# Projection stage: the second normalised rows return from memory by quarters and are turned by VectorE, in place of TensorE's transposes

**Profile.** One profiled execution on the slowest core, in us unless ns is written; L12 is line 12 of the kernel. 1 busy time (PEld: TensorE's weight loads), 2 busy tenths in 40 slices (PEclk: granted clock), 3 DMA queues, 4 the chain that ended last, 5 costly groups with the idle time before them and its releaser, 6 DMA issues. The chain is left out here.

```text
span 2972.8 us, 31554 instructions
## 1 busy us (share of the span) xinstructions
PE 2756.4 (93%) x9158; PEld 1323.8 (45%) x9158; DVE 1590.4 (53%) x2573; ACT 697.4 (23%) x1222; POOL 1103.6 (37%) x1151
## 2 busy tenths in 40 slices
PE   7999999899999899899559999999999999999990
PEld 2345445455555354445224444444444444444440
DVE  4477267678877478787623333334343333334335
ACT  2444353466666111111100000000000000000005
POOL 2002001100000123232346655666565665655664
PEclk9999999999999999999779999999999999999995
DMA  8531000400000311211078698986978788899646
GB/s 339 179 117 47 25 25 8 159 12 12 12 12 5 147 56 64 86 64 57 22 243 266 187 314 255 288 263 178 279 216 267 197 234 249 274 292 302 171 101 254
DMA packets 189230, 466.53 MB, mean 157 GB/s; under 512 B 21850, under 2 KB 46746, under 8 KB 187738
## 3 DMA queue, kind: packets, MB, share of 16 engines
q1 hardware_dynamic: 137466, 311.95, 29.4%
q0 software_dynamic: 51680, 153.50, 21.3%
HBM read 361.44 MB, written 99.75 MB: 155 GB/s over the span
## 5 line engine op out<-in xcount | busy, mean ns | idle before, releaser
L1683 PE MATMUL ex_pH<-ex_wi,ex_xT 128*128 x2096 | 945.1, 594 | 13.7 <-DVE ex_xT L1596 12.4
L1538 POOL DMA_INDIRECT ex_xg<-s_u,ex_gidx x536 | 599.6, 1119 | 165.5 <-issue 160.2
L1683 PEld LDWEIGHTS ex_pH<-ex_wi,ex_xT 128*128 128x128 f32 x2096 | 388.7, 191 | 454.9 <-issue 454.9
L1700 PE MATMUL ex_pY<-ex_wo,ex_hT 128*128 x1040 | 467.5, 592 | 0.0
L1596 DVE STREAM_TRANSPOSE ex_xT<-ex_xg 128x1024 f32<-128x1024 f32 x132 | 164.2, 1244 | 358.2 <-DMA ex_xg<-s_u,ex_gidx 358.1
L1700 PEld LDWEIGHTS ex_pY<-ex_wo,ex_hT 128*128 128x128 f32 x1040 | 197.6, 190 | 248.7 <-issue 248.7
L1557 POOL DMA_INDIRECT s_acc<-ex_y,ex_sidx x130 | 211.9, 1630 | 187.1 <-DVE ex_y L1634 121.7
L1634 DVE SCALAR_TENSOR_TENSOR ex_y<-ex_pY,ex_wgt,ex_G 128x1024 f32<-128x1024 f32 x130 | 166.9, 1284 | 184.9 <-PE ex_pY L1700 164.7
L1585 ACT ACTIVATE ex_hT<-ex_pG 128x256 f32<-128x256 f32 x130 | 49.9, 384 | 869.5 <-PE ex_pG L1670 862.8
L638 PE MATMUL fr_pF<-fr_uT,fr_wf 128*128 128x512 f32 x512 | 224.9, 595 | 1.3 <-ACT fr_uT L332 1.3
L1600 DVE TENSOR_TENSOR ex_h<-ex_silu,ex_pH 128x256 f32<-128x256 f32 x131 | 54.7, 418 | 309.1 <-ACT ex_silu L1576 303.9
(11 more groups left out here) (276 smaller groups left out, 3166.8 us busy)
## 6 DMA issues: line engine op xcount, KB each, us to landing
ex_wi<-in_w_exp_in SPq DMA_DIRECT2D x64, 2048.0 KB
ex_wo<-in_w_exp_out SPq DMA_DIRECT2D x64, 1024.0 KB
fr_wq<-in_w_ada SPq DMA_DIRECT2D x32, 512.0 KB, 4.8
ex_xg<-s_u,ex_gidx POOLq DMA_INDIRECT x536
fr_wf<-in_w_in SPq DMA_DIRECT2D x16, 512.0 KB, 5.6
mx_x<-in_x SPq DMA_DIRECT2D x16, 512.0 KB
s_u<-v SPq DMA_DIRECT2D x16, 512.0 KB, 2.8
s_acc<-mx_x SPq DMA_DIRECT2D x16, 512.0 KB, 2.7
```

The source lines that it names most:

```text
L1538: nc.gpsimd.indirect_dma_start(xg[:, u, g, :], None, u2_q, bass.IndirectOffsetOnAxis(ap=gidx[:, u, g:g + 1].bitcast(U32), axis=0)).then_in ...
L1683: m = nc.tensor.matmul(pH[:], xT[:, u, k, :], wi[:, bass.ds(slot, 1), k, :].rearrange("p a f -> p (a f)"), start=(k == 0), stop=(k == KD - 1))
L1700: m = nc.tensor.matmul(pY[:, h, :], hT[:, c, :], wo[:, bass.ds(slot, 1), c, h * 512:(h + 1) * 512].rearrange("p a d -> p (a d)"), start=(c ...
```

**Old kernel.**

- time, median of 3 runs: 2974.78 us (2974.44 to 2975.02)
- the profiled execution: 2974.65 us, span 2972.8 us
- TensorE matmuls, whole span: 2756.4 us busy (93%)
- 1300 to 1340 us, within this stage: TensorE 40.00 us busy, VectorE 30.69, ScalarE 6.20, GpSimd 14.79; granted clock 1.00
- 1212 to 1216 us (round 8): TensorE 1.01 of 4.00 us busy, granted clock 1.00
- 1216 to 1220 us: TensorE 3.12 of 4.00 us busy, granted clock 0.57
- L1391, the transposes, 128 of them: 18.1 us busy
- L1182, ScalarE's copy of them, 16: 16.4 us busy, 1024 ns each
- store of x to `acc_d` (s_acc<-mx_x), 512 KB: 2.7 us median to landing
- issue of one such transfer by SyncE (L1102, L1133, L1136): 0.32 to 0.33 us
- L1596, VectorE's turn of 128x1024 in the experts' stage: 1244 ns each

**Computes.**

```python
def encoder_layer(x, c, p):
    ...
    u = ln_plain(x) * (1.0 + scale1) + shift1
    x = ln_affine(DN_ALPHA * x + gate1 * mixer(u, p), p['ln1_g'], p['ln1_b'])
    u = ln_plain(x) * (1.0 + scale2) + shift2
    x = ln_affine(DN_ALPHA * x + gate2 * moe(u, p), p['ln2_g'], p['ln2_b'])

def moe(u, p):
    ...
    scores = jax.nn.sigmoid((xt @ p['w_router']).astype(jnp.float32))
    ...   # the best 4 of 8 groups, then the best 6 of 64 experts, and their weights
    routed = routed_experts(xt, idx, w, p['w_exp_in'], p['w_exp_out'])
    shared = swiglu(xt, p['w_sh_in'], p['w_sh_out'])
    return (routed + shared).reshape(B, S, D)
```

**Patch.**

`u` is no longer transposed by TensorE and copied by ScalarE. After its store to memory has landed, four transfers bring it back into `uq`, each with 256 of the features; the four quarters of a tile's rows lie on the partitions such that VectorE's transpose of 32x32 blocks gives `uT`, with the features in another order. The weights `w_router` and `w_sh_in` are put into that order ahead of the run, as `w_exp_in` was already. `ut` has one buffer instead of two. VectorE's turn of tile i + 1 stands within the choice of experts for tile i, and tile 0's stands in round 1, after the addition of the recurrent half. TensorE's wait for `z_ready` moves to the shared expert's output matmuls.

```diff
-        attT, stg, ut = keep[0], ..., keep[2][:].rearrange("p (s n) d -> p s (n d)", s=2)
+        attT, stg, ut = keep[0], ..., keep[2][:].rearrange("p (s n) d -> p s (n d)", s=2)[:, 0, :]
+        uq = keep[2][:].rearrange("p (s n) d -> p s (n d)", s=2)[:, 1, :].rearrange("p (g f) -> p g f", g=4)
...
@@ SyncE
                     sp.wait_ge(u2_ready, i + 1)
-                    sp.dma_start(u2_d[i * P:(i + 1) * P, :], ut[:, i % 2, :]).then_inc(u2_stored[i % 2], 16)
+                    sp.dma_start(u2_d[i * P:(i + 1) * P, :], ut).then_inc(u2_stored, 16)
+                    sp.wait_ge(u2_stored, 16 * (i + 1))
+                    if i:
+                        sp.wait_ge(ut_turned, i)
+                    for q in range(4):
+                        sp.dma_start(uq[32 * q:32 * q + 32, :, :], u2_d[i * P:(i + 1) * P, q * 256:(q + 1) * 256].rearrange("(g j) f -> j g f", g=4)).then_inc(uq_in, 16)
...
@@ ScalarE
-                act.wait_ge(ut_mm, i)
-                if i > 1:
-                    act.wait_ge(log_mm, i - 1)
-                nc.scalar.activation(uT, pU[:].rearrange("p a (k t) -> p (a k) t", t=P), ACT.Copy).then_inc(ut_copied, 1)
...
@@ VectorE
+            def turn(i):
+                dve.wait_ge(uq_in, 64 * (i + 1))
+                if i:
+                    dve.wait_ge(log_mm, i)
+                nc.vector.transpose(uT.rearrange("p k (g j) -> p g k j", g=4), uq.rearrange("p g (k i) -> p g k i", i=32)).then_inc(ut_turned, 1)
...
                 step(nc.vector.tensor_tensor(ch[:].rearrange("p (g e) -> p g e", e=8), ch[:].rearrange("p (g e) -> p g e", e=8),
                                              gm[:].unsqueeze(2).to_broadcast([P, N_GRP, 8]), ALU.add))
+                if i + 1 < NT:
+
+                    turn(i + 1)
                 passed(dve, apart)
...
+                if i == 1:
+                    turn(0)
                 if 1 <= i <= NT:
                     gate(i - 1)
...
@@ TensorE
-                if 1 <= i <= NT:
-                    pe.wait_ge(u2_ready, i)
-                    if i > 1:
-                        pe.wait_ge(z_ready, i - 1)
-                    for k in range(KD):
-                        m = nc.tensor.transpose(pU[:, k // 4, (k % 4) * P:(k % 4 + 1) * P], ut[:, (i - 1) % 2, k * P:(k + 1) * P], ident)
-                    m.then_inc(ut_mm, 1)
...
-                    pe.wait_ge(ut_copied, i)
+                    pe.wait_ge(ut_turned, i)
...
                     pe.wait_ge(ht_copied, i)
+                    if i > 1:
+                        pe.wait_ge(z_ready, i - 1)
                     pe.wait_ge(wso_folded, FC * ((i - 1) // KT + 1))
```

More of the change, by code:

```diff
@@ L1041, in mixing @@
         rb, ln, iota, tokf = sb("mx_rb", [P, N_EXP]), sb("mx_ln", [P, 2, D]), sb("mx_iota", [P, N_EXP]), sb("mx_tokf", [P, 1])
-        attT, stg, ut = keep[0], keep[1][:].rearrange("p b g t -> p b (g t)"), keep[2][:].rearrange("p (s n) d -> p s (n d)", s=2)
+        attT, stg, ut = keep[0], keep[1][:].rearrange("p b g t -> p b (g t)"), keep[2][:].rearrange("p (s n) d -> p s (n d)", s=2)[:, 0, :]
+        uq = keep[2][:].rearrange("p (s n) d -> p s (n d)", s=2)[:, 1, :].rearrange("p (g f) -> p g f", g=4)
         xt = sb("mx_x", [P, NX, D])
@@ L1088, in mixing @@
             sem("var1"), sem("rstd1"), sem("x1_ready"), [sem(f"z_stored{s}") for s in range(NX)], sem("var2"), sem("rstd2"), sem("u2_ready"),
-            [sem("u2_stored0"), sem("u2_stored1")])
-        ut_mm, ut_copied, h_mm, silu_ready, h_ready, ht_mm, ht_copied = (sem("ut_mm"), sem("ut_copied"), sem("h_mm"), sem("silu_ready"), sem("h_ready"),
+            sem("u2_stored"))
+        uq_in, ut_turned, h_mm, silu_ready, h_ready, ht_mm, ht_copied = (sem("uq_in"), sem("ut_turned"), sem("h_mm"), sem("silu_ready"), sem("h_ready"),
                                                                         sem("ht_mm"), sem("ht_copied"))
@@ L1143, in _ @@
                 sp.wait_ge(z_stored[s], 16 * ((NT - 1 - s) // NX + 1))
-            for s in range(2):
-                sp.wait_ge(u2_stored[s], 16 * NT // 2)
             sp.wait_ge(tables_ready, 4)
@@ L1248, in norms @@
                     dve.wait_ge(ln_in, 16)
-                z, u = xt[:, i % NX, :], ut[:, i % 2, :]
+                z, u = xt[:, i % NX, :], ut
                 stats(z, 0, EPS / ALPHA ** 2, V1, var1)
@@ L1255, in norms @@
                 stats(z, 1, EPS, V2, var2)
-                if i >= 2:
-                    dve.wait_ge(u2_stored[i % 2], 16 * (i // 2))
-                    dve.wait_ge(ut_mm, i - 1)
+                if i:
+                    dve.wait_ge(u2_stored, 16 * i)
                 step(nc.vector.scalar_tensor_tensor(u, z, mv[:, 1, 0:1], mrow[:, i // KT, 1, :], ALU.subtract, ALU.mult))
@@ L1829, in layout @@
                     gate_w[c, 64 * s:64 * s + 64, 2 * d + g, 64 * s:64 * s + 64] = w[name][d, 2 * c + s]
+    by_quarters = lambda a: a.reshape(a.shape[:-2] + (4, KD, 32, a.shape[-1])).swapaxes(-4, -3).reshape(a.shape)
     per_chan = lambda a: a.reshape(-1, KL, P).transpose(1, 2, 0)
@@ L1841, in layout @@
                            w["w_out"][D_ATT:].reshape(KL, P, D).transpose(1, 0, 2)], 1),
-        "w_router": w["w_router"].reshape(KD, P, N_EXP).transpose(1, 0, 2), "router_bias": w["router_bias"],
+        "w_router": by_quarters(w["w_router"]).reshape(KD, P, N_EXP).transpose(1, 0, 2), "router_bias": w["router_bias"],
         "ln1": np.stack([w["ln1_g"], w["ln1_b"]]), "ln2": np.stack([w["ln2_g"], w["ln2_b"]]),
-        "w_exp_in": w["w_exp_in"].reshape(N_EXP, 4, KD, 32, 2 * D_E).transpose(0, 2, 1, 3, 4).reshape(N_EXP, D, 2 * D_E), "w_exp_out": w["w_exp_out"], "w_sh_in": w["w_sh_in"], "w_sh_out": w["w_sh_out"],
+        "w_exp_in": by_quarters(w["w_exp_in"]), "w_exp_out": w["w_exp_out"], "w_sh_in": by_quarters(w["w_sh_in"]), "w_sh_out": w["w_sh_out"],
         "rope": rope_tables(),
```

**Predicted.** A closed loop of 31.3 us a tile, against TensorE's 26.2 us of work, plus 1.5 us for the clock: 5.4 us more than now, 76 us over 14 tiles, about 5 us at each end; predicted 3055 us, between 3022 and 3082.

**Outcome.** The kernel now needs 2.9% more time.

The changed kernel takes 3061.95 us (median of 4 runs, 3058.55 to 3064.25) against 2974.9 us of the kernel before on the same chip: 87 us more, a ratio of 1.0292 with a 95% interval of 1.028 to 1.0305. The profiled execution has a span of 3062.4 us, against 2972.8 us.

A forecast was written before the change was run, and what follows sets the result against it.

The forecast's parts named there:

- The ring: Projection stage, shared expert's input matmuls back to themselves through turn and attention addition: 31.3 us a tile, 32.8 with the clock.
- From the addition to the end of the second normalisation: Projection stage, attention addition to the end of L1263: 11.69 us a tile, read from the profile before.
- From there to the turn: After L1263: store, four issues and way back take 7.5 us, ending after VectorE's 6.20 us of work.
- Turn and hand-over: VectorE's turn of the returned rows, 1.24 us as in the experts' stage, plus hand-overs of 0.4 us.
- From the shared expert's matmuls to the addition: From L1407 to the attention addition: 10.50 us from the rows, with 1.5 us for the clock added on the loop.
- The mis-sized term: TensorE's matmuls after its idle time in the loop: slower, 1.5 us more a tile.
- The way through memory: Store of u and return: 3.7 us to land, four issues of 0.33 us, 2.5 us back; 7.5 us in all.
- First and last tile: Ends of the projection stage: about 5 us each for the longer way.
- The total: Whole kernel: 3055 us, between 3022 and 3082 us; slower with a chance of 0.93.
- The strongest way to the other side: Turned rows in place before the attention half ends; TensorE stays full, wins 1.2 us on 16 tiles: 2956 us; faster 0.05.

**Why the prediction held, and where a term was off.**

The main cause of the 87 us (2974.9 to 3061.95 us) is a ring that the change closes. The shared expert's input matmuls of a tile wait for VectorE's turn; the turn waits for the rows to go to memory and back; the rows wait for the tile's attention addition; and that addition waits for an attention half which TensorE does only behind the shared expert's matmuls of the tile before. The ring takes 33.39 us a tile on average, while TensorE alone set 27.35 us before. With the second attention half moved ahead of the shared expert's matmuls, and no other work, the kernel took 3006.17 us, 56 us less. With all added work done in the kernel before, but TensorE's own transposes feeding the matmuls, it took 2992.83 us. So the order of the waits makes most of the loss, and the work of turning makes little of it. Some 26 us of the loss go through TensorE's clock, which falls while TensorE waits in the ring: with the wait filled by five matmuls whose results nothing reads, the kernel took 3035.46 us.

The prediction said 3055 us, within 3022 to 3082 us, and slower with a chance of 0.93. Point by point:

- That TensorE sets the pace before, and that the change turns this into a ring: right. After, the shared expert's matmuls start 0.05 us behind the end of the turn, at a tile where TensorE stood idle for 4.58 us. Some 5 us had been forecast.
- The ring's terms, forecast against one tile of the trace. From the addition to the end of the second normalisation 11.69 against 11.67 us. From there to the turn 7.5 against 7.75 us. Turn and hand-over 1.64 against 1.30 us. From the shared expert's matmuls to the addition 12.0 (10.50 and 1.5 for the clock) against 13.28 us. The sum, 32.8 us, met a tile of 34.00 us and a mean of 33.39 us.
- The mis-sized term is the clock's. 1.5 us a tile had been forecast, from eight matmul records that took 5.08 instead of 3.60 us behind an idle time of 3.87 us. At the tile of the terms just given the shared expert's matmuls took 9.81 us instead of 7.03, 2.78 us more, which is all of the 13.28 less 10.50 us; over the 16 tiles they were busy for 151.0 us instead of 115.5, 2.2 us more a tile. On the ring the clock stayed low for longer: at the next tile it was granted at 0.50 from 1334 to 1338 us and 0.81 in the 4 us after, while in the kernel before it was at 0.57 from 1216 to 1220 us and at 1.00 in the 4 us after. So one place where the clock fell did not give the price of another; why it stayed low for longer here was not tried. With five extra matmuls done in the wait the period fell to 31.05 us, close to the 31.3 us that had been summed without the clock.
- The way through memory was right as a sum and not in its parts: store to first transfer back 2.73 us (3.7 forecast), four issues 1.75 us (1.3), the last issue to the turn 3.25 us (2.5). It ends 1.79 us behind VectorE's own work in the trace, and VectorE waits 22.7 us for it in all. The page "DMA: Bandwidth & Descriptors" of the Trainium skill advises in "Rules for kernel authors" to issue a DMA early, compute, and wait on its semaphore late, as the fixed setup cost then overlaps. The trace agrees that the way overlaps, and shows what is left: VectorE's 5.97 us of work placed between cover most of the 7.75 us but not all; how much of the way is setup no run here shows.
- First and last tile: 5 us each had been forecast for the longer way to the shared expert. Ahead of the first addition 0.5 us appeared, behind the last one 4.0 us; the rest of the first tile's price sits in the step after it (32.62 against 27.61 us).
- Not in the sum: the two rounds of the pipeline in which VectorE folds new projection weights for the second sequence. They take 76.26 instead of 68.32 us, 7.9 us more. Most of it needs no ring: with the added work alone, for whose result TensorE does not wait, they took 74.40 us, 6.1 us more. In both kernels SyncE issues the last two weight loads behind its wait for the store, 4.5 us after the store instead of 1.2; what this delay costs by itself was not tried.
- The total: right, and in part by luck. The forecast's terms, 14 tiles at 5.4 us (76 us) and 10 us for the ends, gave 3061 us, of which 3055 was chosen. The trace has 13 steps from tile to tile at 6.04 us, 78.5 us with the first tile's 5.0 among them, two more with the folding's 7.9 us, and 4.5 us outside the steps. A step cost more than forecast, the ends less.

The strongest way to the other side, 2956 us with TensorE full and relieved of its transposes, needed the turned rows in place before the attention half ended. In the trace that half ended at 1329.37 us, and the turned rows were there at 1333.89 us, 4.5 us later.

What stays open: in the kernel that did the added work beside the old transposes, three of sixteen stores of u landed 2 to 2.5 us later than usual (4.6 to 5.3 us from issue to the next issue instead of 2.7), and so did one with the attention half moved ahead (4.74 us); none did in the changed kernel. What delayed them was not tried.

**What to carry to other kernels.**

When work is moved off the busiest engine, ask what that engine will wait for afterwards, and follow the wait round until it comes back to the same engine: if that way is longer than the engine's work per tile, the way is the new time, however little the moved work costs. A wait on TensorE is paid twice where it lowers the clock for the matmuls behind it. Before giving up such a change, look for work in the ring that can stand ahead of the wait: here one moved attention half, with nothing else changed, gave back 56 of 87 us.

**What the runs showed of the hardware.**

TensorE's clock did not fall at every wait of nearly the same length. With the attention half moved, TensorE waited 3.57 us at one tile; the granted clock stayed at 1.00 and the shared expert's matmuls took 7.13 us. In the changed kernel, after a wait of 3.84 us, they took 9.81 us. The windows view of the kernel with the attention half moved, around that wait:

```profile
1351.00:1355.00 4.00, 3.18 (x8) 1.14 (x6) 1.01 (x6) 0.00 (x0) 3.08 (x4) 1.00 0.68 150
1355.00:1359.00 4.00, 1.25 (x3) 0.68 (x4) 2.34 (x6) 0.00 (x0) 1.28 (x2) 1.00 0.32 113
1359.00:1363.00 4.00, 4.00 (x11) 1.72 (x9) 3.72 (x8) 0.00 (x0) 0.00 (x0) 1.00 0.00 0
```

The first three numbers of a row are its length and TensorE's busy time with its instructions: 1.25 of 4.00 us busy in the middle one, and the clock (1.00, before the DMA share) unmoved.

A tile's way to memory and back on to other partitions, 512 KB each way, took 7.0 and 7.75 us from the last write of u to the turn at two successive tiles of the changed kernel (1291.62 to 1298.63, and 1324.89 to 1332.64 us), of which the four issues took 1.75 us.
